# Sharing the first head pair's token mixes and moving its key sums and low ranks into the last input units

**Profile.** The page is one execution under the profiler, slowest core; times in us unless marked ns, Lnnn a source line. Parts: engine busy times, 40 slices in busy tenths (PEclk is TensorE's granted clock), DMA queues, the critical chain, the costliest instruction groups (busy, mean ns, idle before and its releaser), DMA issues.

```text
span 1545.2 us, 34037 instructions
## 1 busy us (share of the span) xinstructions
PE 1486.3 (96%) x14104; PEld 1418.4 (92%) x14104; DVE 1089.2 (70%) x1811; ACT 474.9 (31%) x994; POOL 422.7 (27%) x263
## 2 busy tenths in 40 slices
PE   6999889998999999999999999999999999999999
PEld 6999776786899999999999999878999999999999
DVE  6998875664647884966956965564568669469487
ACT  4011264444212412313314322664233142141231
POOL 0000100001224333343333332120333334333432
PEclk9999999999999999999999999999999999999999
DMA  8543440002234344444443464223433444444433
GB/s 321 176 147 99 136 120 17 10 11 80 92 110 139 121 152 162 143 157 156 143 163 130 168 197 150 68 93 106 160 119 138 157 157 143 163 143 155 149 135 111
DMA packets 54897, 204.65 MB, mean 132 GB/s; under 512 B 22432, under 2 KB 24736, under 8 KB 36384
## 3 DMA queue, kind: packets, MB, share of 16 engines
q1 hardware_dynamic: 25776, 102.37, 19.2%
q0 software_dynamic: 12528, 82.84, 15.7%
q10 hardware_dynamic: 16480, 17.78, 3.7%
HBM read 193.26 MB, written 11.55 MB: 133 GB/s over the span
## 4 chain that ended last, share of the span: by engine, by line
PE 75%; DVE 9%; ACT 2%; issue 2%; DMA 1%; POOL 1%; DVEq 0%; POOLq 0%; ACTq 0%
PE PS L1515 8%; PE PS L1517 8%; PE PS L1516 8%; PE PS L1530 7%; PE PS L1532 7%; PE PS L1531 7%; PE PS L741 2%; PE PS L823 2%; PE PS L742 2%; PE PS L743 2%; PE PS L816 1%; PE PS L1267 1%; PE PS L1269 1%; PE PS L1271 1%; PE PS L1034 1%
## 5 line engine op out<-in xcount | busy, mean ns | idle before, releaser
L1515 PE MATMUL PS<-XH,WH 128*128 128x320 f32 x960 | 297.2, 310 | 2.1 <-POOL WL L598 1.3
L1516 PE MATMUL PS<-XL,WH 128*128 128x320 f32 x960 | 296.6, 309 | 0.0
L1517 PE MATMUL PS<-XH,WL 128*128 128x320 f32 x960 | 296.6, 309 | 0.0
L598 POOL TENSOR_TENSOR WL<-WR,WH 128x2048 fp32r<-128x2048 f32 x32 | 149.0, 4657 | 171.3 <-DMA WH<-in_w 171.3
L587 POOL TENSOR_TENSOR WL<-WR,WH 128x512 fp32r<-128x512 f32 x96 | 137.5, 1455 | 171.7 <-DMA WH<-in_w 86.7
L1515 PEld LDWEIGHTS PS<-XH,WH 128*128 128x128 f32 x960 | 180.2, 188 | 3.0 <-issue 2.9
L1516 PEld LDWEIGHTS PS<-XL,WH 128*128 128x128 f32 x960 | 180.2, 188 | 0.1
L1517 PEld LDWEIGHTS PS<-XH,WL 128*128 128x128 f32 x960 | 180.2, 188 | 0.0
L1530 PE MATMUL PS<-HB,WH 128*128 128x320 f32 x512 | 159.2, 311 | 2.9 <-DVE X L2895 1.7
L1532 PE MATMUL PS<-HB,WL 128*128 128x320 f32 x512 | 158.8, 310 | 0.0
L1531 PE MATMUL PS<-HB,WH 128*128 128x320 f32 x512 | 158.8, 310 | 0.0
(11 more groups left out here) (497 smaller groups left out, 3591.6 us busy)
## 6 DMA issues: line engine op xcount, KB each, us to landing
WR<-in_w SPq DMA_DIRECT2D x87, 1024.0 KB, 4.9
WH<-in_w POOLq DMA_DIRECT2D x54, 1024.0 KB, 5.4
WH<-in_w POOLq DMA_DIRECT2D x32, 768.0 KB, 4.7
X<-in_xT SPq DMA_DIRECT2D x16, 320.0 KB, 6.5
out<-X ACTq DMA_DIRECT2D x8, 320.0 KB, 2.2
x_spill<-X ACTq DMA_DIRECT2D x7, 320.0 KB, 2.3
X<-x_spill ACTq DMA_DIRECT2D x7, 320.0 KB, 5.9
u_rows<-UF ACTq DMA_DIRECT2D x4, 320.0 KB, 5.5
```

The costliest lines, as they stand in the source:

```text
L598: nc.gpsimd.tensor_tensor(WL[:, r], WR[:, r], WH[:, r].bitcast(F32), ALU.subtract).then_inc(w_split, 2)
L1515: mm(out, wh[:, k, wc], XH[:, k, cols], start=(k == 0), stop=False)
L1516: mm(out, wh[:, k, wc], XL[:, k, cols], start=False, stop=False)
L1517: last = mm(out, wl[:, k, wc], XH[:, k, cols], start=False, stop=(k == KT - 1))
```

**Old kernel.**

| | before |
|---|---|
| median of 3 runs | 1541.0 us (1537.91 to 1544.86) |
| the profiled execution, its own time | 1546.92 us |
| its span | 1545.2 us |
| PE / PEld busy | 1486.3 us (96%) / 1418.4 us (92%) |
| DVE / ACT / POOL busy | 1089.2 us (70%) / 474.9 us (31%) / 422.7 us (27%) |
| 160 to 180 us: PE, DVE, ACT busy; granted clock | 19.66, 16.43, 5.44 us; 1.00 |
| 180 to 200 us: PE, DVE, ACT busy; granted clock | 13.69, 15.82, 7.98 us; 0.74 |
| 200 to 220 us: PE, DVE, ACT busy; granted clock | 16.91, 12.07, 13.61 us; 1.00 |

**Reference program.**

```python
def ab_layer(x, g_norm, p, shift_prev, s_rwkv, h_re, h_im):
    z = rms_norm(x, g_norm) @ p['w_in']
    oa, shift_new, s_new = rwkv7_mix(z[..., :A_COLS], shift_prev, s_rwkv, p)
    ob, hr, hi = s5_mix(z[..., A_COLS:], h_re, h_im, p)
    y = x + jnp.concatenate([oa, ob], axis=-1) @ p['w_out']

def rwkv7_mix(za, shift_prev, s0, p):
    z_prev = jnp.concatenate([shift_prev[:, None], za[:, :-1]], axis=1)
    zs = za + p['mu'] * (z_prev - za)                       # the token mixes
    r, k, v, wl, al, gl = jnp.split(zs, cuts, axis=-1)
    w = -softplus(-(p['w0'] + tanh(wl) @ p['w2'])) - 0.5    # low ranks
    decay = exp(-exp(w))
    a = sigmoid(p['a0'] + al @ p['a2'])
    g = sigmoid(gl) @ p['g2']
    kk = k * p['k_k']
    kk = kk / max(sqrt(sum(kk * kk)), 1e-12)                # the key sums, by head
    k = k * (1.0 + (a - 1.0) * p['k_a'])
    b_vec = kk * a
    ...                                                     # scan over the tokens
    bonus = sum(r * k * p['r_k']) * v
    return (layer_norm(o) + bonus) * g, za[:, -1], s_final
```

**Change tried.** The first pair's mixes go the way of the later pairs': ScalarE writes mu times the shifted columns, VectorE adds the rest. The gate's tile (13) is mixed and activated during front(0). Key sums, their spread and both low ranks become entries of S5_AT in units 16 and 17, and the bonus sums move behind the first gram product. Two small state outputs are issued by GpSimd instead of ScalarE. In the later pairs the GLU products and the bonus move to other places, and the bonus to another bank. A multiplication by ones (finish_3) becomes a copy.

```diff
-LORA_AT = ((17, 21), (17, 30))
+LORA_AT, KK_AT = ((16, 24), (16, 39)), ((17, 3), (17, 9))
...
         def bonus_bank(p):
-            return 2 if p == 0 else 6
+            return 2 if p == 0 else 0
...
-                pool.wait_ge(mixed, 3)
-                mix(0, RKV[:, 0]).then_inc(r_mixed, 1)
+                pool.wait_ge(hs_ready, 4)
+                pool.dma_start(o_s5p, HE[:, :, :]).then_inc(s5_stored, 16)
+                pool.dma_start(o_s5s, HB[:, :, 2]).then_inc(s5_stored, 16)
...
             S5_AT[LORA_AT[0]], S5_AT[LORA_AT[1]] = (wa, 0, 0), (wa, 0, 1)
+            S5_AT[KK_AT[0]], S5_AT[KK_AT[1]] = (kk, 0), (kk_back, 0)
...
             def wa(p, low):
...
                 if p == 0 and low == 0:
-                    pe.wait_ge(lora_act, 2)
+                    pe.wait_ge(lora_act, 1)
...
             def bonus(p):
...
                 if p > 0:
-                    pe.wait_ge(b_ready, p + 1)
+                    pe.wait_ge(gh_ready, 2 * p - 1)
                 else:
                     pe.wait_ge(unit_evac, 2 * N_IN)
-                if p > 0:
-                    pe.wait_ge(*((glu_tanh, 2) if p == 1 else (ab_out, p - 1)))
...
             def outputs_in(p):
...
-                pe.wait_ge(*((bonus_ready, p + 2) if p + 1 < NPAIR else (ab_out, p)))
+                pe.wait_ge(*((glu_tanh, 2) if p == 0 else (ab_out, p)))
...
             def front(p):
...
                 by_token(p, 0)
                 step(1)
+                pe.wait_ge(*((unit_evac, 2 * N_IN - 1) if p == 0 else (bonus_ready, p + 1)))
+                gram(p, 0)
                 if p == 0:
-                    pe.wait_ge(unit_evac, 2 * N_IN - 1)
-                gram(p, 0)
+                    bonus(0)
                 step(2)
                 if p > 0:
                     pe.wait_ge(se_ready, p)
                 by_token(p, 1)
+                if p > 0:
+                    glu(p, 0, range(0, 2))
                 step(3)
...
                 gram(p, 1)
+                if p > 0:
+                    glu(p, 0, range(2, 4))
                 step(4)
                 by_token(p, 2)
-                if p > 0:
-                    glu(p, 0, range(0, 2))
                 step(5)
                 by_token(p, 3)
-                if p > 0:
-                    glu(p, 0, range(2, 4))
                 step(6)
                 by_token(p, 4)
+                if p > 0:
+                    glu(p, 1, range(0, 2))
                 step(7)
+                if p > 0:
+                    glu(p, 1, range(2, 4))
                 pe.wait_ge(tok_ready, 5 * p + 5)
                 gram(p, 2)
-                if p > 0:
-                    glu(p, 1)
...
             def rwkv():
-                kk(0)
-                kk_back(0)
-                bonus(0)
                 for p in range(NPAIR):
...
             def in_stage():
...
                 ends(3)
+                act.dma_start(W2[:, :], w2a2).then_inc(lowrank_in, 16)
                 inputs_apart(3)
                 gelu_square(2)
-                gelu_tanh(2)
-                act.dma_start(W2[:, :], w2a2).then_inc(lowrank_in, 16)
                 act.dma_start(RST, cst[:, C_RST:CST_COLS]).then_inc(rst_in, 16)
                 act.wait_ge(hs_ready, 4)
-                act.dma_start(o_s5p, HE[:, :, :]).then_inc(stored, 16)
-                act.dma_start(o_s5s, HB[:, :, 2]).then_inc(stored, 16)
+                mix_shift(12, TL[:, 0])
+                mix_shift(4, RKV[:, 1])
                 low_ranks()
+                gelu_tanh(2)
+                mix_shift(8, RKV[:, 2])
+                low_rank(0, 0)
+                rate_in(0)
+                mix_shift(0, RKV[:, 0])
                 squares(0)
-                low_rank(0, 0)
                 low_rank(0, 1)
+                kk_root(0)
                 decays(0)
-                kk_root(0)
+                mix_shift(13, TL[:, 1])
                 gelu_square(3)
-                gelu_tanh(3)
-                act.wait_ge(shift_ready, 17)
-                act.dma_start(o_shift, ZL[:, :, :]).then_inc(stored, 16)
...
             def reads_in(p):
...
-                o(tt(ARS[p % 2][:, :, 1], five(RKV[:, 0]), five(T3), M))
+                last = tt(ARS[p % 2][:, :, 1], five(RKV[:, 0]), five(T3), M)
+                if p == 0:
+                    last.then_inc(feat_ready, 1)
+                    evac_in(17)
+                else:
+                    o(last)
...
             def in_stage(steps):
...
                 evac_in(15)
+                mix_in(1, 12, TL[:, 0]).then_inc(mixed, 1)
                 gelu_arg(2)
+                mix_in(2, 4, RKV[:, 1]).then_inc(mixed, 1)
                 gelu_out(2)
-                mix_first()
                 dve.wait_ge(unit_evac, 2 * N_IN - 2)
                 last_columns(0, 10)
+                mix_in(3, 8, RKV[:, 2]).then_inc(mixed, 1)
                 decay_sums(0)
+                mix_in(4, 0, RKV[:, 0]).then_inc(r_mixed, 1)
                 evac_in(16)
                 rates(0)
+                kk_inverse(0)
                 bonus_terms(0)
-                evac_in(17)
-                dve.wait_ge(unit_evac, 2 * N_IN)
-                last_columns(10, A_TILES)
-                kk_inverse(0)
                 kk_scale(0)
                 beta_kappa(0)
                 reads_in(0)
-                bonus(0)
+                dve.wait_ge(unit_evac, 2 * N_IN)
+                last_columns(10, A_TILES)
                 gelu_arg(3)
-                gelu_out(3)
...
             def end(p):
...
                 tile_gh(p, 1)
-                if nxt:
-                    bonus(p + 1)
                 sample_hs(p)
                 if nxt:
                     reads_in(p + 1)
+                    bonus(p + 1)
```

More of the change, by code:

```diff
@@ L363, in hybrid_step @@
         pt_tr, pt_ready, pv_done, o_hi, o_lo = sem("pt_tr"), sem("pt_ready"), sem("pv_done"), sem("o_hi"), sem("o_lo")
-        stored = sem("stored")
+        stored, s5_stored = sem("stored"), sem("s5_stored")
         def norm_bank(L):
@@ L608, in _ @@
             gt, M, A, S_ = nc.gpsimd.tensor_tensor, ALU.mult, ALU.add, ALU.subtract
[L610 to L618, removed]
             def masked(a, src):
@@ L842, in wa @@
                 halves(wa_bank(p, low), W2[r, p * P:(p + 1) * P], TL[r, 0]).then_inc(wa_done, 1)
[L844 to L859, removed]
             def kk(p):
@@ L879, in kk_back, with beside, part @@
                 last.then_inc(kk_spread, 1)
+            S5_AT = {(7, 3): (s5_transposes, 0), (7, 27): (s5_ends, 0), (8, 12): (s5_kernel, 0), (8, 48): (s5_transposes, 1),
+                     (9, 45): (s5_ends, 1), (10, 33): (s5_kernel, 1), (12, 9): (s5_transposes, 2), (12, 18): (s5_ends, 2),
+                     (13, 39): (s5_kernel, 2), (14, 18): (s5_transposes, 3), (14, 39): (s5_ends, 3), (15, 30): (s5_kernel, 3)}
+            for j5, at in enumerate(((10, 21), (13, 15), (15, 15), (17, 6))):
+                for j in range(4):
+                    S5_AT[at[0], at[1] + 9 * j] = (s5_y, j5, j)
+            S5_AT[LORA_AT[0]], S5_AT[LORA_AT[1]] = (wa, 0, 0), (wa, 0, 1)
+            S5_AT[KK_AT[0]], S5_AT[KK_AT[1]] = (kk, 0), (kk_back, 0)
+            def beside(i):
+                def part(n):
+                    at = (2 * i + (n - 1) // 48, (n - 1) % 48 + 1)
+                    if at in S5_AT:
+                        step, *what = S5_AT[at]
+                        step(*what)
+                return part
             def ln_mean(p):
@@ L906, in gate @@
                 pe.wait_ge(ln_scaled, p + 1)
+                if p == 0:
+                    pe.wait_ge(lora_act, 2)
                 pe.wait_ge(lowrank_in, 32)
@@ L1701, in low_ranks, with gate_rank @@
                 fn(TL[0:64, 0], TL[0:64, 0], ACT.Tanh).then_inc(lora_act, 1)
+            def gate_rank():
+                act.wait_ge(mixed, 4)
                 o(fn(TL[:, 1], TL[:, 1], ACT.Tanh, scale=0.5))
@@ L1753, in squares @@
             def squares(p):
[L1755 to L1758, removed]
+                act.wait_ge(mixed, 2 * p + (2 if p == 0 else 3))
+                if p > 0:
                     act.wait_ge(feat_ready, p)
@@ L1855, in tiles @@
                     fn(TOK[:, t, 0:4].rearrange("p a c -> p (a c)"), PS[:, TOK_BANK[i], :], ACT.Copy).then_inc(tok_ready, 1)
+                    if p == 0 and i == 1:
+                        gelu_tanh(3)
                     if nxt and i == 1:
                         next_keys(p + 1)
-                    if nxt and i == 2:
+                    if prev and i == 2:
+                        glu(p, 0)
+                    if nxt and i == 3:
                         next_reads(p + 1)
-                if prev:
-                    glu(p, 0)
+                if p == 0:
+                    gate_rank()
+                    act.wait_ge(shift_ready, 17)
+                    act.dma_start(o_shift, ZL[:, :, :]).then_inc(stored, 16)
                 if nxt:
@@ L2035, in transposed @@
                 if i == 0:
-                    act.wait_ge(stored, 16 * 7)
```

(41 more changed lines are left out.)

**Predicted.** TensorE bounds the kernel, but VectorE sets its wait around the change. Gains of 5.5 us (first pair) and perhaps 4 us (later pairs), less 1 us for the clock: 1541.0 - 8.5, about 1532.5 us, between 1525 and 1542 us.

**Effect.** Faster: a run takes 0.71% less time than it did.

The changed kernel takes 1530.79 us (median of 7 runs, 1527.39 to 1532.84) against 1541.0 us before (7 runs, 1537.91 to 1545.61): the ratio is 0.9929, with a 95% interval of 0.9913 to 0.9945, so about 10 us less. The profiled execution took 1532.61 us, its span is 1530.9 us.

The account below looks back on a forecast made before the run.

Parts of the forecast that it names:

- The first pair: Input stage to the first pair's transposes: stage ends near 188.3 us, transposes start 6.4 us earlier; 5.5 us gained after the bonus.
- a lower clock: TensorE after the new wait at the first low rank: 1 us taken off the gain.
- The bonus sum between the transposes and the products: First pair, bonus sum now between the transposes and the products: gives 1 us back.
- The waits of the output products for the bonus: Each later pair: output products no longer wait for the bonus, 0.9 us each; with the GLU products perhaps 4 us.
- The products of the GLU: Later pairs: GLU products fill waits between the state steps; together with the bonus waits perhaps 4 us.
- The strongest way to slower: Wait near 164 us drops TensorE's clock, early norm waits several microseconds more; ends near 1545 us; slower given 0.12.

**Why the prediction was right.**

The forecast was 1532.5 us, 8.5 us less; measured were 1530.79 us, about 10 us less. The main cause is shown from two sides: TensorE starts the first head pair's transposes 3.65 us sooner after the input stage's last S5 kernel product, and in the later pairs it loses three waits for the bonus (0.9 us each) and two for a tanh behind a table load (1.08 us each). With the later pairs' changes alone the kernel took 1534.54 us against 1541.62 us; the first pair's changes alone took 1534.88 us. From that S5 product to the mixer's first output product the time fell from 248.3 and 246.3 us (two profiles) to 237.2 us.

Point by point:

- The first pair. The forecast had TensorE wait some 3.3 us for the first low rank and 0.8 us for the key norm (the root of the key sums, which TensorE spreads over the columns), had VectorE ready in time, and had the transposes 6.4 us earlier, less 1 us for a lower clock. The first wait was 3.04 us, the second 0.18 us, and VectorE was ready 4.4 us ahead. The sum itself has a slip: it ends the input stage at 188.3 us, but its own terms, laid on the time line of the kernel before, end near 189.0 us (182.7 us, less a wait of 0.34 us at the low ranks' old place, and 3.3, 0.8 and 2.6 us on top); the shorter waits made up for that. The mis-sized term is the clock: from 164.3 to 171.1 us the granted clock was 0.51, the four matmuls of the low rank took 2.40 us instead of 1.34 us, and fifteen of the input unit's came 0.27 us apart instead of 0.15, about 3 us in all where 1 us had been taken off. The transposes came 3.65 us earlier. With the four new pieces placed 15 to 21 matmuls later in the units, so that nothing waited at the first low rank, the clock stayed at full, the transposes came another 5.8 us sooner, and the kernel took 1526.04 us.
- The bonus sum between the transposes and the products was to give 1 us back. TensorE does wait 1.36 us for it; but the time from the first transposes to the values' products is 11.19 us now against 10.22 and 11.32 us in two profiles of before. In that stretch the granted clock was 0.83 and 0.74 in those two profiles and is 1.00 now, so what the bonus costs there and what the clock gives back are not separated.
- The waits of the output products for the bonus, 0.9 us in each of three pairs, are gone as forecast.
- The products of the GLU, the gate on the S5 mixer's output, were to fill waits between the state steps (the products that carry the recurrent state from chunk to chunk). That step failed, though it came out on the right side. I call front the time from a pair's first transposes to its values' products, in which those waits lie. In pair 1, where the GLU products moved in the same way, the front stayed (17.02 us against 17.05 us): over the later pairs 1.3 us of waits for token copies went, but the waits for the state steps rose from 2.0 to 2.9 us. What gained in pairs 2 and 3 (16.5 us, against 19.4 and 19.2 us in one profile of before and 17.7 and 17.5 us in the other) was ScalarE's order: the tanh of the GLU stood behind five token copies with a table load of 1.28 us ahead of it, and TensorE waited 1.08 us for it, in some executions with a stretch at half clock behind it. With only that tanh moved one copy ahead, and TensorE's order untouched, those fronts fell to 16.62 us and the kernel took 1537.41 us against 1541.62 us. So the later pairs brought about 7 us and not 4.
- The strongest way to slower, that the clock drops behind the new wait and the key norm then waits for engines queued in each other's order, was half right. The clock dropped, but the norm waited only 0.18 us: VectorE had caught up, and stood idle for 2.29 us until the slow unit was done, before it came to the norm.

The forecast total was near because two errors had opposite signs: about 1 us too much for the first pair, 3 us too little for the others. That they nearly cancelled is luck.

The Trainium skill, in "ScalarE: Activation LUTs", section "What ACT_TABLE_LOAD costs", gives 1283 ns for the load and 1380 ns more for a drain. The trace agrees with the first (1.28 us); of the second it shows nothing here, as the tanh starts 1.29 us after the load's start (305.76 and 307.05 us).

**What to carry to other kernels.**

A piece put into a busy engine's stream has to be placed behind the moment at which its input is ready, read from the trace of the engine that makes the input: here a place 21 matmuls too early cost 5 to 6 us, half of it in the clock behind the wait. When instructions on the busy engine wait for a small function of ScalarE, look for a table load ahead of that function; moving the function one step ahead on ScalarE was worth 0.84 us in a front here (17.46 to 16.62 us, both without the slow stretch), and moving the products as well only 0.14 us more. And line up two traces at a marker ahead of the change before subtracting them: here 2.8 us of the 14.3 us between the two spans lay before the first piece that was moved on TensorE.

**What the runs showed of the hardware.**

Equal waits of TensorE have unequal prices. After 3.04 us of idling the granted clock was at 0.51 for the next 6.8 us. After a wait of 1.08 us, for the GLU's tanh in pairs 2 and 3, it fell to 0.50 in three cases of eight and stayed at full in five, in two kernels profiled twice each. So the two profiles of the kernel before differ by 3.4 us in these two fronts for this alone.

ScalarE's table load doesn't wait with the function that needs it. In the changed kernel the load for the key norms' root starts at 173.29 us, before TensorE has begun the key sums (174.24 us), so that the root itself, which TensorE releases at 175.45 us, starts without it:

```profile
173.29 1.28 ACT L1765 ACT_TABLE_LOAD   x1
175.45 0.18 ACT L1765 ACTIVATE KN<-PS 128x10 f32<-128x10 f32 x1 [0.87 <-PE PS L841]
```

In the fronts of pairs 2 and 3 of the kernel before nothing was left to hide it behind: the load stood behind the last token copy on ScalarE (it started at 305.76 us, the copy at 305.14 us took 0.60 us), and the products that fed the tanh were already done.
